# A rank-16 projection in a gated-linear-attention layer, dealt to four column groups of TensorE

**Trace summary.** The page is one execution under the profiler, slowest core; times in us unless marked ns, Lnnn a source line. Parts: engine busy times, 40 slices in busy tenths (PEclk is TensorE's granted clock), DMA queues, the critical chain, the costliest instruction groups (busy, mean ns, idle before and its releaser), DMA issues.

```text
span 1303.1 us, 19432 instructions; the slowest of 8 cores (1298.4 to 1303.1 us)
## 1 busy us (share of the span) xinstructions
PE 1238.6 (95%) x6628; PEld 602.8 (46%) x6628; DVE 664.6 (51%) x893; ACT 528.5 (41%) x1011; POOL 159.9 (12%) x295
## 2 busy tenths in 40 slices
PE   2679899999999999999999999999999999999996
PEld 1244445554444554445544455445544455444542
DVE  1158733444859244573447543583544734465335
ACT  1354056334153452536434354335525364343531
POOL 2201001111013010021101110021100111012001
PEclk9989899999999999999999999999999999999998
DMA  9999715957555554455625464265634555344631
GB/s 175 204 219 211 195 34 145 216 124 185 216 200 174 202 219 149 171 166 194 222 101 188 159 254 175 103 220 195 226 134 171 175 201 206 118 145 164 226 114 65
DMA packets 38432, 226.77 MB, mean 174 GB/s; under 512 B 4528, under 2 KB 4544, under 8 KB 17088
## 3 DMA queue, kind: packets, MB, share of 16 engines
q1 hardware_dynamic: 34272, 197.70, 42.5%
q0 software_dynamic: 4064, 27.84, 13.4%
HBM read 215.61 MB, written 37.75 MB: 194 GB/s over the span
## 4 chain that ended last, share of the span: by engine, by line
PE 84%; DVE 7%; DMA 5%; issue 2%; ACT 1%; POOL 0%; DVEq 0%; POOLq 0%; SPq 0%; ACTq 0%
PE ps L529 61%; PE ps L541 15%; DMA arena<-w_blk 3%; DMA arena<-x 2%; DVE arena L914 2%; PE ps L650 1%; PE ps L636 1%; PE ps L643 1%; PE ps L637 1%; DVE arena L956 1%; PE ps L577 1%; PE ps L569 1%; DVE arena L963 1%; DVE arena L919 1%; PE ps L615 1%
## 5 line engine op out<-in xcount | busy, mean ns | idle before, releaser
L529 PE MATMUL ps<-arena 128*128 128x512 bf16 x4096 | 902.0, 380 | 10.2 <-DMA arena<-w_blk 6.4
L529 PEld LDWEIGHTS ps<-arena 128*128 128x128 bf16 x4096 | 399.4, 98 | 482.9 <-issue 18.9
L541 PE MATMUL ps<-arena 128*128 128x512 bf16 x1024 | 227.7, 379 | 4.8 <-DVE arena L963 4.1
L541 PEld LDWEIGHTS ps<-arena 128*128 128x128 bf16 x1024 | 98.5, 98 | 125.8 <-issue 11.6
L914 DVE TENSOR_TENSOR arena<-arena 128x1024 f32<-128x1024 f32 (+3 forms) x80 | 98.9, 1236 | 50.3 <-ACT arena L768 43.0
L808 DVE TENSOR_SCALAR arena<-arena 128x1024 bf16<-128x1024 f32 x32 | 24.1, 753 | 129.5 <-POOL arena L1006 129.5
L724 ACT CAST arena<-ps 128x1024 bf16<-128x1024 f32 x32 | 32.4, 1013 | 142.0 <-PE ps L541 142.0
L881 DVE SCALAR_TENSOR_TENSOR arena<-arena,ps 128x256 f32<-128x256 f32 x128 | 53.0, 476 | 53.9 <-PE ps L643 53.9
L941 DVE TENSOR_TENSOR arena<-ps,arena 128x512 bf16<-128x512 f32 x64 | 44.1, 690 | 66.5 <-PE ps L529 66.2
L963 DVE TENSOR_TENSOR arena<-ps,arena 128x1024 f32<-128x1024 f32 x32 | 39.0, 1219 | 70.8 <-PE ps L541 70.8
L968 DVE SCALAR_TENSOR_TENSOR arena<-arena 128x1024 f32<-128x1024 f32 x32 | 40.8, 1281 | 63.2 <-POOL arena L1040 63.2
(11 more groups left out here) (93 smaller groups left out, 941.9 us busy)
## 6 DMA issues: line engine op xcount, KB each, us to landing
arena<-wscr SPq DMA_DIRECT2D x120, 1024.0 KB, 5.7
arena<-x SPq DMA_DIRECT2D x64, 512.0 KB, 6.8
arena<-w_blk POOLq DMA_DIRECT2D x26, 1024.0 KB, 15.8
wscr<-arena SPq DMA_DIRECT2D x20, 1024.0 KB, 12.5
y<-arena SPq DMA_DIRECT2D x32, 512.0 KB, 6.0
arena<-w_pool_group POOLq DMA_DIRECT2D x1, 512.0 KB, 28.1
arena<-g_final SPq DMA_DIRECT2D x1, 512.0 KB, 38.5
arena<-w_al POOLq DMA_DIRECT2D x1, 32.0 KB, 23.8
```

The source lines that it names most:

```text
L529: r = eng.matmul(pb, lhsT=sl[:, k, c0:c0 + 128], rhs=rhs[:, k, :], start=(k == 0), stop=(k == 7))
L541: r = eng.matmul(pp[:, cb * 512:(cb + 1) * 512], lhsT=lhs[:, k, s * 128:(s + 1) * 128], rhs=sl[cb][:, k, :], start=(k == 0), stop=(k == 7))
```

**Old kernel.**

| | us |
|---|---|
| median of 3 runs (lowest to highest) | 1304.8 (1304.59 to 1304.93) |
| the profiled execution | 1304.67 |
| its slowest core, first to last instruction | 1303.1 (core 1; the others 1298.4 to 1302.3) |
| TensorE busy, of that span | 1238.6 (95%) |
| VectorE, ScalarE, GpSimd busy | 664.6, 528.5, 159.9 |
| granted TensorE clock, mean of the eight cores | 0.990 to 0.997 of full |

**Reference program.**

```python
h = rmsnorm(x, g_norm) * (1.0 + scale[:, None]) + shift[:, None]
z = h @ w_in                                            # 1024 -> 7184 columns
(pv, pg, q, k, v, gg, a_low, mg_pool, mg_gla) = jnp.split(z, SPLIT_POINTS, axis=-1)
...                                                     # a_low: 16 columns
log_a = jax.nn.log_sigmoid((a_low @ w_alpha_up + b_alpha).astype(jnp.float32)) / GLA_GATE_NORMALIZER
o = gla_chunked(q, k, v, log_a)                         # per head, in chunks
...
merged = (jax.nn.sigmoid(mg_pool) * (y_pool @ w_pool_out)
          + jax.nn.sigmoid(mg_gla) * (y_gla @ w_gla_out))
out = merged @ w_out
return rmsnorm(x + gate[:, None] * out, g_final)
```

**Patch.** The eight products of `al` no longer go to one place of the array. Product k goes to column group k mod 4: its output lies on PSUM partitions 32(k mod 4) to 32(k mod 4)+31, and `tile_position` names the group. For that the 16 weight columns are padded with zeros to 32. Products k and k+4 sum in the same group, so the bank holds four partial sums, of blocks (0, 4), (1, 5), (2, 6), (3, 7). ScalarE copies all 128 partitions of the bank to `alT`. `w_alpha_up`, padded with 16 zero rows and repeated four times, has 128 rows, so that the `up` product, over 128 partitions in place of 16, adds the four partial sums as it multiplies. `w_al` grows from 128x128 to 128x256 and `w_alpha_up` from 16x512 to 128x512 (f32 in memory). The order of the steps, the waits and the banks stay.

```diff
-    din("w_al", [128, 128])
+    din("w_al", [128, 256])
-    din("w_alpha_up", [16, 512])
+    din("w_alpha_up", [128, 512])
...
-        w_up = A.new([16, 512], BF16)
-        wal = A.new([128, 8, 16], BF16)
+        w_up = A.new([128, 512], BF16)
+        wal = A.new([128, 8, 32], BF16)
...
-        alT = A.new([16, T], BF16)
+        alT = A.new([128, T], BF16)
...
                     pb = ps1("al", ti, 0)
                     for k in range(8):
-                        r = eng.matmul(pb[0:16, :], lhsT=wal[:, k, :], rhs=hTt[:, k, :], start=(k == 0), stop=(k == 7))
+                        c0 = 32 * (k % 4)
+                        r = eng.matmul(pb[c0:c0 + 32, :], lhsT=wal[:, k, :], rhs=hTt[:, k, :], start=(k < 4), stop=(k >= 4),
+                                       tile_position=(0, c0))
                     r.then_inc(S["m_al"], 1)
...
-                    eng.copy(out=alT, in_=ps1("al", ti, 0)[0:16, :]).then_inc(S["e_al"], 1)
+                    eng.copy(out=alT, in_=ps1("al", ti, 0)).then_inc(S["e_al"], 1)
...
+    pad16 = lambda a, axis: np.concatenate([a, np.zeros_like(a)], axis=axis)
-        w_blk=f(np.stack(blk)), w_al=f(w["w_in"][:, AL_COL:AL_COL + 16].reshape(8, 128, 16).transpose(1, 0, 2).reshape(128, 128)),
+        w_blk=f(np.stack(blk)), w_al=f(pad16(w["w_in"][:, AL_COL:AL_COL + 16].reshape(8, 128, 16).transpose(1, 0, 2), 2).reshape(128, 256)),
...
-        w_alpha_up=f(inputs["w_alpha_up"][0]), g_final=f(inputs["g_final"]))
+        w_alpha_up=f(np.tile(pad16(np.asarray(inputs["w_alpha_up"][0], dtype=np.float32), 0), (4, 1))), g_final=f(inputs["g_final"]))
```

**After the run.** About level: a run takes 0.45% less time than it did.

The changed kernel takes 1298.7 us (median of 5 runs, 1298.31 to 1300.0) against 1304.59 in the same session: ratio 0.9955, 95% interval 0.9941 to 0.9970. That is 5.9 us faster, by more than 0.2%, and inside the range; the forecast value, 1296.2, was 2.5 us lower. The measured time lies above the span of the forecast alone (1294.6 to 1297.1). Two later sessions, on two chips, gave 0.9952 (0.9939 to 0.9964) and 0.9956 (0.9943 to 0.9968). The profiled execution took 1298.77 us. Executions in which the cores of one die ran longer at a lower granted clock (0.82 against 0.99 in one of them) are left out of the times and ratios here.

What follows compares the result with a forecast made beforehand. TensorE holds 84% of the chain of waits, with `al` on it in seven of eight tiles. Saving 7 x 1.21 = 8.5 us from 1304.67, with 0 for the start, gives 1296.2 us; range 1294.5 to 1299.8.

Steps and rivals of the forecast that it cites:

- the forecast alone: Prediction without rivals, 63 in 100: four groups stream at once and seven tiles keep the saving; 1296.2 us, spanning 1294.6 to 1297.1.
- A: Rival, 17 in 100: `al` products overlap only partly, by spaced weight loads (1298.5 us) or streams two at a time (1298.9).
- the start moved by more than 1 us: Sign at the program's start, before tile 1's `al`: a shift above 1 us would make the prediction wrong.
- Part 1, four groups at once: `al` in tiles 1 to 7: last matmul starts 0.30 us after the first instead of 1.51, saving 1.21 us per tile.
- B: Rival, 13 in 100: `al` matmuls don't overlap, distances stay 0.216 us, nothing saved, 1304.7 us.
- C: Rival, 7 in 100: each change of column group makes the array wait, `al` costs 0.63 to 0.67 us more, 1309.2 us.
- A's second half: In `al`, streams go two at a time: last start at 0.68 us, 5.8 us saved in all, 1298.9 us.
- The cover in tiles 3 to 7: `wo` 0's block 7 waits for VectorE's last addition, hidden by `al`: 1.33 us of cover, so the 1.21 saving fits.
- Parts 2 and 3: ScalarE's copy to `alT` and `up`, both over 128 partitions: nothing on the path; `up`'s 0.1 us seam goes without gain.
- Tile 0: First tile's `al`: saves nothing, since TensorE idles 5.09 us behind it for tile 1's x.
- Part 4, the loads at the start: Larger `w_al` and `w_alpha_up` loads, 0.147 MB more on GpSimd's queue: between -1.0 and +0.9 us, taken as 0.
- The chain at the start was to go through x still: Sign at the start: the chain of waits still hangs on tile 1's x, landing between 66 and 68 us.

**Why the prediction was right, and where it was not.**

The sign and the place of the gain were right; the forecast value was 2.5 us too low. That the time lies inside the range is luck: the forecast alone ended at 1297.1, the range went on to 1299.8 to hold A, and 1298.7 came out near A's 1298.5 for a reason that isn't A's. By one of its own signs the prediction was wrong: the start moved by more than 1 us.

- *Part 1, four groups at once:* right. Predicted 1.21 us saved per tile, measured 1.27 to 1.31. The term was a little small: the issue distance is 0.003 to 0.004 us, not `ada`'s 0.027, and there are six of it beside the full distance, not three. (The upper bound, 1.51 - 0.22, is 1.29 and not 1.30; the sum doesn't use it.) Seven tiles gave 8.9 us, predicted 8.5. The Trainium skill's 4 ns between packed matmuls ("TensorE: Matmul & The Clock Gate", Part 3) gave 9.0; the trace, with 3 to 4 ns, agrees.
- *A and B* fall with the windows: no load waits for another group, and the streams don't go two at a time: 1.04 us, what A's second half asks for, is what two groups take, and four take 0.62. *C* falls too, and with it the rule of the Trainium skill ("TensorE: Matmul & The Clock Gate", Part 3) that a weight load overlaps only another row group's matmuls: all eight loads share the row group and take 0.12 us together while matmuls of 0.38 us run.
- *The cover in tiles 3 to 7:* right, and as thin as said. L961 ends at 1124.48 + 0.69 = 1125.17, the load of block 7 of `wo` 0 follows at 1125.29 after 0.25 us of idle time, and the 16 matmuls still take 3.63 us, as in the earlier trace rows. Block 7 could start at 1125.17 + 0.14 = 1125.31 and was due at 1123.85 + 1.51 = 1125.36: only 0.05 us more could have been saved before this wait gave the rest back.
- *Parts 2 and 3:* right. The copy (L700) took 0.59 us in tile 7, against 0.57 with 16 partitions, and `up` doesn't idle for it. `up` has lost its seam on the way in, and `wo` 1 waits 0.68 us for L966 where it waited 0.58: the tenth went into the wait.
- *Tile 0:* its own `al` gave nothing, as said.
- *Part 4, the loads at the start,* is the step that failed. It said between -1.0 and +0.9 us and took 0; it is 3.0. The chain at the start was to go through x still; it goes through `pvT1`. It had the turns right for x, which came earlier by more than 3 us, and then put `pvT1` later by the queue's own time alone ("with the extra at 70.1"). But the turns that x won are turns that `pvT1` lost: each added packet ahead of it lets about one packet of the other queue pass (742 to 664 from 40 to 67 us). `pvT1` came at 75.2. The upper bound came from a stretch in which GpSimd's queue ran by itself, and should have come from the one in which two queues ran.

**What to carry to other kernels.**

A product with few output columns can be dealt to column groups whenever what follows can add the partial sums for nothing; its cost falls with the number of rounds, and what it was hiding must be looked up first. Price an added load where two DMA queues are busy in packets ahead of the transfer that matters, including those each load brings besides its rows, and at the pace of both queues together, not in bytes alone. Ask of every added transfer what it is queued behind: 16 KB took 39 us here.

**What the runs showed of the hardware beyond that.**

- Matmuls of different column groups pass each other. With two products of one group next to each other in the list, four still ran 0.02 us after the start, and eight took 0.63 us. The Trainium skill says that matmuls start and end strictly in the order of the program ("TensorE: Matmul & The Clock Gate", Part 3); for the starts this run disagrees.
- Each load on GpSimd's queue shows 16 packets beside its rows: 4208 for one more load of 128 rows, 4160 for three more of 16 with 48 rows, 4032 for one load less with 16 rows less, against 4064.
- Going from weight tiles of 128 columns to narrower ones and back costs 0.1 us on each side: from start to start it is 0.31 us in place of 0.216 in the kernel before (one place, 16 columns) and with four groups and with two (32 columns).
